# Row-quartered loads and VectorE block transposes in place of TensorE transposes in an output stage

### Which function is being tuned?

```python
y = jnp.concatenate([y_conv, y_mla, y_mlstm], -1).reshape(B, L, N_MIX_HEADS, HEAD_DIM)   # 16 heads of 64
y = rms_norm(y, mix_norm_g.reshape(N_MIX_HEADS, HEAD_DIM)).reshape(B, L, MIX_WIDTH)
h1 = layer_norm(DN_ALPHA * x + jnp.einsum('blm,md->bld', y, w_out), ln1_g, ln1_b)
moe = hier_moe(h1.reshape(B * L, D), w_group, b_group, w_expert, b_expert, e_gate, e_up, e_down).reshape(B, L, D)
ple = jnp.einsum('blp,pd->bld', p, w_pe) * jax.nn.sigmoid(jnp.einsum('bld,de->ble', h1, w_pg))
out = layer_norm(DN_ALPHA * h1 + moe + ple, ln2_g, ln2_b)
```

### What was edited?

The head outputs and the embedding rows are loaded in another layout: partition quarter j (32 partitions) receives the j-th quarter of the features, for all four row quarters of the tile side by side. A load becomes four loads of 32 partitions each. The head normalisation keeps its shapes, with the gain row stored as one quarter on each partition quarter. VectorE then turns all 32x32 blocks of a tile with one transpose instruction that writes `hT` (or `pT`) directly. The TensorE transposes of `y` and `p`, their PSUM tiles and the copies out of PSUM by VectorE and ScalarE are gone. A slot of `y` or `p` comes free when VectorE has turned it.

```diff
+def load_quartered(eng, dst, src, sem):
+    width = src.shape[1] // QUARTERS
+    for j in range(QUARTERS):
+        eng.dma_start(dst[j * UNIT:(j + 1) * UNIT, :, :], src[:, j * width:(j + 1) * width].rearrange("(i t) f -> t i f", t=UNIT)).then_inc(sem, 16)
+
+def quarters_turned(dve, dst, src):
+    return dve.transpose(dst.rearrange("p c (i t) -> p i c t", t=UNIT), src.rearrange("p i (a c) -> p i c a", a=UNIT))
...
-        self.mixg = place.at("op_mixg", R_MIXG, [P, D])
+        self.mixg = place.at("op_mixg", R_MIXG, [P, D // QUARTERS])
...
-        eng.dma_start(self.y[:, t % 2, :], d["Y"][rows(t)]).then_inc(self.y_loaded[t % 2], 16)
+        load_quartered(eng, self.quartered(t), d["Y"][rows(t)], self.y_loaded[t % 2])
+
+    def gained(self, dve, t):
+        return dve.tensor_tensor(self.quartered(t), self.quartered(t), self.mixg[:, :].unsqueeze(1).broadcast_to([P, QUARTERS, D // QUARTERS]), ALU.mult)
...
-        eng.dma_start(self.mixg[:, :], row_of_layer(d["mix_norm_g"], layer)).then_inc(self.mixg_loaded, 16)
+        for j in range(QUARTERS):
+            mine = d["mix_norm_g"][ds(layer, 1), j * D // QUARTERS:(j + 1) * D // QUARTERS]
+            eng.dma_start(self.mixg[j * UNIT:(j + 1) * UNIT, :], mine.broadcast_to([UNIT, D // QUARTERS])).then_inc(self.mixg_loaded, 16)
...
                 for t in range(NT - 2):
-                    sp.wait_ge(ty_done, 2 * (t + 1))
+                    sp.wait_ge(yT_ready, t + 1)
...
             def _(pe):
-                def y_turned(t):
...
-                    for c in range(KC):
-                        last = pe.transpose(typ[c // 4][:, c % 4, :], y[:, t % 2, c::KC], ident[:, :])
...
                 def outputs(t):
-                    pe.wait_ge(ty_dve, t + 1)
-                    pe.wait_ge(ty_act, t + 1)
+                    pe.wait_ge(yT_ready, t + 1)
...
-                def p_turned(k):
-                    pe.wait_ge(p_loaded[k % 2], 16 * (k // 2 + 1))
-                    if k:
-                        pe.wait_ge(pT_ready, k)
-                    for c in range(2):
-                        last = pe.transpose(ptp[:, c, :], pp[:, k % 2, c::2], ident[:, :])
-                    last.then_inc(pt_done, 1)
...
-                y_turned(0)
                 for t in range(NT):
-                    if 0 < t < NT - 2:
-                        y_turned(t + 1)
                     outputs(t)
-                    if t + 1 == NT - 1:
-                        y_turned(t + 1)
...
                 pe.wait_ge(l_ready, NT)
-                p_turned(0)
-                p_turned(1)
                 embeddings(0)
                 gates(1, 0)
                 pe.wait_ge(r_ready, 1)
-                pe.wait_ge(pT_ready, 2)
...
-                    if i == 2:
-                        pe.wait_ge(r_ready, 2)
-                    p_turned(P_ORDER.index((i, 0)))
...
-                    if i >= 3:
-                        p_turned(P_ORDER.index((i - 3, 1)))
                     embeddings(i)
...
             def _(act):
-                def y_copied(t):
-                    act.wait_ge(ty_done, 2 * t + 2)
-                    act.activation(hT[:, t, 4:8, :], typ[1], ACT.Copy).then_inc(ty_act, 1)
...
-                    act.dma_start(pp[:, k % 2, :], of_layer(d["p_all"], layer)[rows((DEFERRED if late else EARLY)[i])]).then_inc(p_loaded[k % 2], 16)
+                    load_quartered(act, pp4(k), of_layer(d["p_all"], layer)[rows((DEFERRED if late else EARLY)[i])], p_loaded[k % 2])
...
             def _(dve):
-                    TT(y[:, s, :], y[:, s, :], mixg[:, :], ALU.mult).then_inc(y_ready, 1)
-
-                def y_copied(t):
-                    dve.wait_ge(ty_done, 2 * t + 1)
-                    dve.tensor_copy(hT[:, t, 0:4, :], typ[0]).then_inc(ty_dve, 1)
+                    out.gained(dve, t).then_inc(y_ready, 1)
+
+                def y_turned(t):
+                    dve.wait_ge(y_ready, t)
+                    quarters_turned(dve, hT[:, t], out.quartered(t)).then_inc(yT_ready, 1)
...
+                def p_turned(k):
+                    i, late = P_ORDER[k]
+                    dve.wait_ge(p_loaded[k % 2], 16 * QUARTERS * (k // 2 + 1))
+                    if late:
+                        dve.wait_ge(s_out, 64)
+                    elif i >= 2:
+                        dve.wait_ge(e_done, i - 1)
+                    quarters_turned(dve, pTd[:, i] if late else pT[:, i % 2], pp4(k)).then_inc(pT_ready, 1)
...
                     layer_normed(t)
                     if t + 2 < NT:
-                        y_copied(t + 2)
+                        y_turned(t + 2)
+                    if t == NT - 2:
+                        p_turned(0)
+                        p_turned(1)
...
                 gate(0)
+                p_turned(2)
...
                 for i in range(1, len(EARLY)):
                     gate(i)
+                    if i + 2 < len(EARLY):
+                        p_turned(P_ORDER.index((i + 2, 0)))
+                        p_turned(P_ORDER.index((i - 1, 1)))
```

More of the change, by code:

```diff
@@ L130, in row_of_layer @@
     return ap[ds(layer, 1), :].broadcast_to([P, ap.shape[1]])
+QUARTERS = 4
+def load_quartered(eng, dst, src, sem):
[4 more added lines that the diff above has]
+    return dve.transpose(dst.rearrange("p c (i t) -> p i c t", t=UNIT), src.rearrange("p i (a c) -> p i c a", a=UNIT))
 def layer_norm_steps(dve, st, x, stats, mv, rstd_in, hold):
@@ L1493, in load_y, with quartered @@
     def load_y(self, eng, d, t):
-        eng.dma_start(self.y[:, t % 2, :], d["Y"][rows(t)]).then_inc(self.y_loaded[t % 2], 16)
+        load_quartered(eng, self.quartered(t), d["Y"][rows(t)], self.y_loaded[t % 2])
+    def quartered(self, t):
+        return self.y[:, t % 2, :].rearrange("p (i n) -> p i n", i=QUARTERS)
+    def gained(self, dve, t):
+        return dve.tensor_tensor(self.quartered(t), self.quartered(t), self.mixg[:, :].unsqueeze(1).broadcast_to([P, QUARTERS, D // QUARTERS]), ALU.mult)
     def load_first(self, eng, d, layer):
-        eng.dma_start(self.mixg[:, :], row_of_layer(d["mix_norm_g"], layer)).then_inc(self.mixg_loaded, 16)
+        for j in range(QUARTERS):
+            mine = d["mix_norm_g"][ds(layer, 1), j * D // QUARTERS:(j + 1) * D // QUARTERS]
+            eng.dma_start(self.mixg[j * UNIT:(j + 1) * UNIT, :], mine.broadcast_to([UNIT, D // QUARTERS])).then_inc(self.mixg_loaded, 16)
         eng.dma_start(self.g1[:, :], row_of_layer(d["ln1_g"], layer)).then_inc(self.mixg_loaded, 16)
@@ L1778, in _ @@
                 st.wait()
-                dve.wait_ge(out.mixg_loaded, 32)
+                dve.wait_ge(out.mixg_loaded, 16 * QUARTERS + 16)
                 st.did(dve.tensor_tensor(y0, y0, hss[:, :].unsqueeze(2).broadcast_to([P, 16, 64]), ALU.mult))
                 st.wait()
-                dve.tensor_tensor(out.y[:, 0, :], out.y[:, 0, :], out.mixg[:, :], ALU.mult).then_inc(hy_ready, 1)
+                out.gained(dve, 0).then_inc(hy_ready, 1)
                 normalised(1)
@@ L1820, in _ @@
                     if r == 3:
-                        act.wait_ge(out.y_loaded[0], 16)
+                        act.wait_ge(out.y_loaded[0], 16 * QUARTERS)
                         act.activation(hsq[:, :], out.y[:, 0, :], ACT.Square).then_inc(hsq_done, 1)
@@ L1896, in mix_route_experts @@
     w_tok, dx = d["sb_weight"], d["sb_row"]
-    wout, mixg, y, g1, y_loaded = out.wout, out.mixg, out.y, out.g1, out.y_loaded
+    wout, y, g1, y_loaded = out.wout, out.y, out.g1, out.y_loaded
     place = out.place
@@ L1971, in mix_route_experts @@
         among = place.at("ro_among", R_SQ, [P, NE, NE])
+        pp4 = lambda k: pp[:, k % 2, :].rearrange("p (i n) -> p i n", i=QUARTERS)
         G = place.at("ms_G", R_PT, [P, G_ALL])
@@ L1994, in mix_route_experts @@
         gpair = ((bank[4], bank[5]), (bank[0], bank[1]))
-        ptp = bank[7][:, 0:2 * P].rearrange("p (c n) -> p c n", c=2)
         msp = bank[7]
@@ L2003, in mix_route_experts @@
         steps, sq_done, ms_ready, sd_done = (ph.sem(n) for n in ("steps", "sq_done", "ms_ready", "sd_done"))
-        y_ready, ty_done, ty_dve, ty_act, o_done = (ph.sem(n) for n in ("y_ready", "ty_done", "ty_dve", "ty_act", "o_done"))
+        y_ready, yT_ready, o_done = (ph.sem(n) for n in ("y_ready", "yT_ready", "o_done"))
         x_ready, var_ready, xd_done, h1_ready = (ph.sem(n) for n in ("x_ready", "var_ready", "xd_done", "h1_ready"))
@@ L2007, in mix_route_experts @@
             ph.sem(n) for n in ("th_done", "th_dve", "th_act", "l_done", "fold_steps", "lT_ready", "lb_done", "l_ready"))
-        pt_done, pT_ready, g_done, e_done = (ph.sem(n) for n in ("pt_done", "pT_ready", "g_done", "e_done"))
+        pT_ready, g_done, e_done = (ph.sem(n) for n in ("pT_ready", "g_done", "e_done"))
         sig_done, mul_done, base_ready = (ph.sem(n) for n in ("sig_done", "mul_done", "base_ready"))
@@ L2143, in _ @@
             def _(pe):
-                def y_turned(t):
[L2145 to L2148, removed]
-                    for c in range(KC):
```

(32 more changed lines are left out.)

### What does the profiler show before the change?

One profiled execution on the slowest core, in us unless ns is written; L12 is line 12 of the kernel. 1 busy time (PEld: TensorE's weight loads), 2 busy tenths in 40 slices (PEclk: granted clock), 3 DMA queues, 4 the chain that ended last, 5 costly groups with the idle time before them and its releaser, 6 DMA issues. The chain is left out here.

```text
span 2410.7 us, 39658 instructions
## 1 busy us (share of the span) xinstructions
PE 2259.3 (94%) x14524; PEld 1160.4 (48%) x14524; DVE 1159.3 (48%) x2954; ACT 730.1 (30%) x1454; POOL 337.2 (14%) x514
## 2 busy tenths in 40 slices
PE   7999998989999999999699999898989999999986
PEld 3555555657455433333255555455655544333323
DVE  3454545665786322222345554566658752222226
ACT  2555554543211111000145555544423111100012
POOL 1021006830000300000100000297000030000011
PEclk9999999999999999999899999999999999999998
DMA  9567127643510969999753321566324156999976
GB/s 341 171 247 260 60 58 195 186 98 119 194 57 5 368 246 372 406 420 420 273 178 94 123 77 53 149 199 147 130 74 150 32 206 273 360 374 409 420 302 248
DMA packets 229642, 511.87 MB, mean 212 GB/s; under 512 B 60614, under 2 KB 138382, under 8 KB 204088
## 3 DMA queue, kind: packets, MB, share of 16 engines
q1 hardware_dynamic: 181192, 385.63, 44.4%
q0 software_dynamic: 27136, 85.62, 10.1%
q10 hardware_dynamic: 21120, 38.07, 4.2%
HBM read 382.90 MB, written 126.32 MB: 211 GB/s over the span
## 5 line engine op out<-in xcount | busy, mean ns | idle before, releaser
L519 PE MATMUL pj_zp<-pj_w,pj_xT 128*128 128x512 f32 (+1 forms) x1280 | 503.0, 539 | 9.1 <-DMA pj_w<-in_w_in 9.1
L519 PEld LDWEIGHTS pj_zp<-pj_w,pj_xT 128*128 128x128 f32 x1280 | 224.6, 191 | 206.8 <-issue 190.7
L2353 PE MATMUL op_bank<-ex_wgu,h 128*32 128x512 f32 x2688 | 297.1, 594 | 4.6 <-DMA ex_wgu<-in_e_up 4.6
L2176 PE MATMUL op_bank<-op_wout,op_hT 128*128 128x512 f32 x512 | 226.8, 601 | 1.5 <-DVE op_hT L2645 1.5
L2900 DVE TENSOR_TENSOR ex_h<-ex_sil,op_bank 128x256 f32<-128x256 f32 x42 | 17.7, 421 | 368.7 <-ACT ex_sil L2544 368.7
L2353 PEld LDWEIGHTS op_bank<-ex_wgu,h 128*32 128x32 f32 x2688 | 84.7, 110 | 191.9 <-issue 188.8
L2373 PE MATMUL op_bank<-ex_wd,ex_hT 128*32 128x512 f32 x1344 | 156.3, 606 | 8.7 <-DMA ex_wd<-in_e_down 7.2
L2176 PEld LDWEIGHTS op_bank<-op_wout,op_hT 128*128 128x128 f32 x512 | 97.3, 193 | 118.9 <-issue 116.4
L2544 ACT ACTIVATE ex_sil<-op_bank 128x256 f32<-128x256 f32 x42 | 16.1, 384 | 426.6 <-PE op_bank L2353 426.6
L1276 ACT ACTIVATE at_p<-at_s,at_nmx 128x640 f32<-128x640 f32 (+7 forms) x128 | 94.9, 741 | 159.0 <-DVE at_nmx L1239 158.6
L2248 PE MATMUL op_bank<-op_wpg,op_hT 128*128 128x512 f32 x256 | 112.7, 593 | 0.0
(11 more groups left out here) (496 smaller groups left out, 3471.2 us busy)
## 6 DMA issues: line engine op xcount, KB each, us to landing
ex_wgu<-in_e_gate SPq DMA_DIRECT2D x64, 1024.0 KB, 11.5
ex_wgu<-in_e_up SPq DMA_DIRECT2D x64, 1024.0 KB, 14.8
ex_wd<-in_e_down SPq DMA_DIRECT2D x64, 1024.0 KB, 18.4
h<-scratch_XR SPq DMA_DIRECT2D x42, 512.0 KB, 17.0
scratch_XR<-pj_zero POOLq DMA_DIRECT2D x38, 512.0 KB, 7.7
pj_w<-in_w_in SPq DMA_DIRECT2D x8, 2048.0 KB, 18.0
pc_ckv<-in_cache_ckv SPq DMA_DIRECT2D x200, 64.0 KB, 2.1
cv_cch<-scratch_Z POOLq DMA_DIRECT2D x48, 256.0 KB, 4.2
```

Source lines behind the costliest of these rows:

```text
L519: last = pe.matmul(zp[c % ZB][:, 0:cn], xT[:, t % 2, k, :], w[:, k, c0:c0 + cn], start=(k == 0), stop=(k == KC - 1), skip_group_check=True)
L2176: last = pe.matmul(op[n][:, :], hT[:, t, c, :], wout[:, c, n * 512:(n + 1) * 512], start=(c == 0), stop=(c == KC - 1))
L2353: last = pe.matmul(gu[q % 2][part], xT[q % 2][:, c, part], wgu[s][:, :, c, :], start=(c == 0), stop=(c == KC - 1), skip_group_check=True)
```

### How fast was the old version?

| | before |
|---|---|
| three runs, us | 2411.22, 2411.34, 2417.43 |
| median, us | 2411.34 |
| span of the profiled execution, us | 2410.7 |
| TensorE busy | 2259.3 us (94%) |
| VectorE busy | 1159.3 us (48%) |
| ScalarE busy | 730.1 us (30%) |
| output stage of layer 0 | about 601 to 763 us after the span's start |
| gates and embeddings of layer 0 | about 763 to 847 us |

### What was predicted before the run?

TensorE was taken to set the output stage's pace, VectorE in the sample-step tiles, and TensorE the embedding stage. About 2 plus 5.5 us per layer, 15 over two layers, gave 2396.5 us; predicted 2397, between 2384 and 2410.

### What happened to the run time?

The edit cost 0.66% of the run time.

The changed kernel takes 2426.69 us (median of 4 runs, 2424.4 to 2431.93) against 2411.28 us. The ratio is 1.0066, with a 95% interval of 1.0047 to 1.0084: 0.66% slower, where 0.6% faster was forecast.

A forecast was written before the change was run, and what follows sets the result against it.

The forecast's parts named there:

- What it forecast for the embedding stage, 5.5 us per layer: After the output stage, TensorE runs almost without pause; deleted turns and waits (2.06, 1.42, about 2 us) give 5.5 us per layer.
- the 2.06 us counted for the first two turns: Embedding stage: the first two TensorE turns with their waits, 763.21 to 765.27, counted as 2.06 us saved.
- The transpose at 1.2 us: VectorE's transpose of 1024 columns, replacing a 0.69 us copy, estimated at 1.2 us from a 1.22 us reduction.
- A gain of two microseconds per layer from the output stage: Output stage: first six tiles return nearly all their gain; tiles 6 to 8 and the end keep about 2 us per layer.
- VectorE would pace the middle tiles: Output tiles carrying the sample state's steps: VectorE is already full and becomes the pacemaker instead of TensorE.
- the last load of head outputs would hardly move: End of output stage: the state store it waits for (2.81 us wait) moves hardly earlier, and the load takes four issues.
- The way named for a slower end: Strided float transpose at half rate, 2.4 us, adds 1.2 us to each of seven tiles, giving 2415 us; slower chance 0.09.
- the gain of 7.5: Forecast gain per layer over output and embedding stages together, 15 us over two layers.

### Why the prediction of a gain was wrong

**The main cause.** The change loads head outputs and embedding rows in four parts per tile and lets VectorE turn them in place of TensorE. The loss comes mostly from the embedding rows. VectorE turns them in program order, ahead of gates that TensorE needs, and their loads come late: ScalarE issued the two that mattered only after a 13.8 us wait for a store, four issues held its queue up to 4.75 us, and the parts landed 7.1 to 9.1 us after issue (others up to 17.2), while expert weights kept the DMA engines busy. VectorE stood 35.1 us in front of these loads in layer 0, and TensorE waited 8.8 us for one gate behind them (8.5 in layer 1). Between the output stage and the experts the layer took 97.0 us instead of 91.0: 5.3 us gained, 8.8 lost in the wait, and 2.4 lost in the products behind it, which ran at a lower clock (1.93 and 15.48 us against 1.05 and 14.00 with the loads early). With the embedding part of the change alone the kernel was 0.37% slower (1.0023 to 1.0052); with five buffers and the loads issued by SyncE before the weights, the same transposes in the same places made the whole change 0.26% faster than the kernel before (0.9962 to 0.9986).

**What it forecast for the embedding stage, 5.5 us per layer.** The forecast summed TensorE's turns and waits that disappear, and that sum was nearly right: with the loads early TensorE's stage shortened by 5.3 us. (Of the 2.06 us counted for the first two turns, 0.29 was a wait for the routing's logits, which stays.) The failed step was to take "it leaves TensorE" for "it is gained". The turn moved from an engine that came to the data 24 us after the load's issue (795.83 to 819.90 in the trace of before) to one that asks 6 us after it (800.0, issue at 793.61), and whose next instruction is a gate on TensorE's path. The forecast costed the turn and not the wait that moves with it. The trace of before held the signs: the late turn, and a gate of VectorE at 806.13 between load and turn.

**The transpose at 1.2 us.** It measured 2.02 us. The estimate came from a reduction that reads neighbouring elements, while the transpose read every eighth one; with the weights' rows permuted so that it reads neighbours, it took 1.24 us. The head outputs alone cost 0.21% (1.0011 to 1.0030) with the slow transpose and -0.03% (-0.16 to +0.10%) with the fast one, so the mis-sized term is worth about 5 us. The Trainium skill (Advanced Engine Details and Errata, SBUF Cachelines) gives 16-byte lines in SBUF and a penalty where every access touches another one; steps of 32 bytes do that, and the two durations agree with it.

**A gain of two microseconds per layer from the output stage.** The forecast saw that VectorE would pace the middle tiles and that the last load of head outputs would hardly move. Even with the transpose at its forecast length nothing measurable was left. Two waits of TensorE stand in its place. One stands where VectorE comes late to a residual, from its transposes and sample steps: 2.56 us in the changed kernel, 1.51 with the fast transpose. The other stands behind the last head outputs, which in four parts reach ScalarE's squares 13.0 us after the sample state's store is issued and not 10.7: 0.73 us in the changed kernel, and 2.18 with the fast transpose (all in layer 0). In the changed kernel the clock fell behind the 2.56 us wait, and the 32 products of that tile took 15.67 us where 13.97 is usual.

**The way named for a slower end.** It was a transpose of 2.4 us, which would add 1.2 us to seven tiles per layer and outweigh the gain of 7.5, said to give 2415 us; the sum itself gives 2413. The transpose was indeed slower, at 2.02 us, but this cost about 5 us in all and not 17. That the kernel with only the head outputs changed took 2415.47 us is luck: the 2415 held a gain of 11 us from the embedding rows, which that kernel cannot have. And the larger loss was none of the forecast's rivals: it had no term for a load of embedding rows that VectorE waits for.

**The range**, 2384 to 2410 us, left no room for a new wait in the embedding stage.

### What carries over to other kernels?

When a step moves to another engine, follow its input as well as its cost: look up when the old engine came to it after the load, and what stands behind it in the new engine's program. A transpose that leaves the busiest engine is worth its time there only if that engine does not then wait behind the new one: issuing the loads in a quiet stretch of the DMA engines turned a loss of 0.66% into a gain of 0.26%, and putting the turns behind work that others wait for took most of the loss away. Look also at the queue that issues the load, as it may itself stand in front of something else. Size an instruction from a row with the same access pattern, stride included.

### What did the runs show of the hardware?

- VectorE's float transpose in 32x32 blocks takes 1.24 us for 128x1024 when it reads neighbouring elements, and 2.02 us when it reads every eighth one.
- The four parts of a 128 KB load, 32 KB each in 256-byte pieces, landed in up to 17.2 us in the stretch where expert weights kept the DMA engines busy (share 1.00), against 9.1 at most as one load of 1 KB pieces before the change. In a quiet stretch (share 0.22 and less) such parts landed in 2.1 us at most. Four such issues held ScalarE's queue up to 4.75 us, against 0.34 for the single issue before. The Trainium skill (DMA: Bandwidth & Descriptors, Specifications) asks for transfers of 512 bytes or more for full rate; no run here separates the size of the pieces from the number of issues.
- Behind some waits of TensorE its products run slower for a while. In the output tile behind the 2.56 us wait, and in the embedding stage behind the 8.82 us wait, the granted clock (third column from the end) averages 0.89 and 0.85 of 2.4 GHz, between the two levels of 1.2 and 2.4 GHz, where it was 1.00 in the latter stretch before. The first two rows are of the changed kernel, the third of the kernel before:

```profile
704.70:720.30 15.60, 15.54 (x33) 6.79 (x34) 10.75 (x18) 1.48 (x3) 0.00 (x0) 0.89 0.51 119
...
833.00:851.00 18.00, 17.64 (x50) 7.73 (x51) 5.65 (x10) 1.24 (x3) 0.00 (x0) 0.85 0.78 297
```

```profile
833.00:851.00 18.00, 18.00 (x53) 8.69 (x52) 6.19 (x9) 1.74 (x4) 0.00 (x0) 1.00 0.77 303
```

  The products behind the longer wait took 15.48 us against about 14 at the full clock, so that wait cost more than its length. It is not so each time: in the kernel that turns the embedding rows a gate later, the same tile's products took 13.97 us behind a wait of the same 2.56 us:

```profile
704.88 13.97 PE L2186 MATMUL op_bank<-op_wout,op_hT 128*128 128x512 f32 x32 [2.56 <-DVE h L2638]
```
